# The second layer of an MLP by positions in more chunks, and halves of positions that alternate by the weights' rows

### What does this kernel compute?

```python
D_MODEL, SEQ, D_FF_2 = 1024, 512, 4096

def _sqrelu_mlp(h, w1, w2):
    u = jax.nn.relu(h @ w1)
    return (u * u) @ w2

def second_block(x, ...):
    h = x
    for i in range(2):
        hn = _rmsnorm(h, mix_norm_g[i])
        h = h + (_retention(hn, ...) if i == 0 else _chunk_attention(hn, ...))
        h = h + _sqrelu_mlp(_rmsnorm(h, mlp_norm_g[i]), mlp_w1[i], mlp_w2[i])
    return _rmsnorm(h, final_norm_g)
```

### Which lines change?

Three of the four chunks of mlp0 (`BY_ROWS_FIRST = 3`) take the second layer by positions, into `acc`; the last goes by columns, as before. `turn_back` transposes `acc` on TensorE in two parts of 16 transposes, one behind the product t3 of the third chunk, one behind the first unit of the fourth, and VectorE adds them to `x`. Quarters of `w2` of mlp0 lie in the two raw slots ("lent") instead of in `work`, where `acc` is now, so that the next loads into these slots, those of attention among them, wait for the quarters' conversion. In both MLPs a product by positions no longer does one half of the positions with all four row tiles of the weights and then the other half: it does tiles 0 and 1 for both halves, then tiles 2 and 3 for both. ScalarE may convert a weight block ahead of the wait for a unit's end where that block and the one two before go by positions.

```diff
+BY_ROWS_FIRST = MLP_CHUNKS - 1
...
-        in_mlp = [down_0[:, :], part(2048, 2048), part(4096, 2048), part(0, 2048)]
-        in_ffn = [down_0[:, :], raw[:, 1, :], raw[:, 0, :], part(0, 2048)]
+        quarters = [down_0[:, :], raw[:, 1, :], raw[:, 0, :], part(0, 2048)]
...
+        def in_rows(turn):
+
+            return turn >= rows_turn or 0 <= turn - ffn_turns < BY_ROWS_FIRST
+
         def by_rows(b):
 
-            return b >= rows_from and plan[b] in QUARTERS
+            return plan[b] in QUARTERS and in_rows(turn_of(b))
...
-                    for r in range(7):
+                    lent, turn = begins(f) - len(QUARTERS), rows_turn - 1
+                    sp.wait_ge(t2_made, 4 * turn + 2)
+                    sp.wait_ge(t3_made, 2 * (turn + 1))
+                    sp.wait_ge(w_lo, lows[2 * (lent + QUARTERS.index("b22")) + 2])
+                    att_load(0)
+                    sp.wait_ge(w_lo, lows[2 * (lent + QUARTERS.index("t3")) + 2])
+                    for r in range(1, 7):
...
-                if f == "mlp1":
+                if f in ("mlp0", "mlp1"):
+                    m = int(f[-1])
+
                     def up(i, b):
-                        load(w1[1], 0, KT, i * 1024 + 256 * b, 256)
+                        load(w1[m], 0, KT, i * 1024 + 256 * b, 256)
 
                     for i in range(MLP_CHUNKS):
-                        turn = rows_turn + i
+                        turn = first_turn(f) + i
                         here = begins(f) + 11 * i
                         for b in range(0 if i == 0 else 2, 4):
                             up(i, b)
                         if i == 0:
                             sp.wait_ge(unit_done, 2 * begins(f))
-                            load_quarter(w2[1], i, 0, turn, 0, 0)
-                            load_quarter(w2[1], i, 3, turn, 1, 0)
...
+                            load_quarter(w2[m], i, 0, turn, 0, 0)
+                            load_quarter(w2[m], i, 3, turn, 1, 0)
                         sp.wait_ge(w_lo, lows[2 * (here + 2) + 2])
-                        load_quarter(w2[1], i, 2, turn, 1, 1)
+                        load_quarter(w2[m], i, 2, turn, 1, 1)
                         sp.wait_ge(w_lo, lows[2 * (here + 3) + 2])
-                        load_quarter(w2[1], i, 1, turn, 0, 1)
+                        load_quarter(w2[m], i, 1, turn, 0, 1)
+                        if i == MLP_CHUNKS - 1 and f == "mlp0":
+                            continue
...
-            def quarter_rows(kind, turn, half, banks_of):
-
-                def weights_ready(rows):
-                    if kind in ("t2", "t4"):
-                        pe.wait_ge(t_lo, 4 * turn + (1 if kind == "t2" else 3) + rows)
-                    else:
-                        pe.wait_ge(w_lo, low(1 + rows))
+            def quarter_rows(kind, turn, banks_of):
 
                 back = {"b11": 4, "b21": 4, "t2": 8}.get(kind, 2)
-                pe.wait_ge(unit_taken, c.unit.value(1 - back))
                 w = weights(c.unit.n // 2 % 2, 512)
-                bank = banks_of["a" if kind in IN_A else "c"][half]
                 opens, ends = kind in ("b11", "b21", "t1"), kind in ("b21", "b22", "t4")
                 ready = {"b11": a11_ready, "b21": a12_ready, "t4": a12_ready}.get(kind, s_ready)
-                for k in range(4):
-                    if half == 0:
-                        if k % 2 == 0:
-                            weights_ready(k // 2)
-                        pe.wait_ge(ready, 4 * turn + k + 1)
-                    positions = [t[:, P * half:P * (half + 1)] for t in operand(kind, k)]
-                    mm = product(ps[:, bank, :], positions, [t[:, k, :] for t in w], opens and k == 0, ends and k == 3)
-                    if half == 1 and k == 1:
+                steps = [(rows, half) for rows in range(2) for half in range(2)]
+                if kind == "t4" and turn == rows_turn + MLP_CHUNKS - 1:
+                    steps.sort(key=lambda step: step[1])
+                for rows, half in steps:
+                    if half == 0 and kind in ("t2", "t4"):
+                        pe.wait_ge(t_lo, 4 * turn + (1 if kind == "t2" else 3) + rows)
+                    elif half == 0:
+                        pe.wait_ge(w_lo, low(1 + rows))
+                    bank = banks_of["a" if kind in IN_A else "c"][half]
+                    if rows == 0:
+                        pe.wait_ge(unit_taken, c.unit.value(1 + half - back))
+                    for k in (2 * rows, 2 * rows + 1):
+                        if half == 0:
+                            pe.wait_ge(ready, 4 * turn + k + 1)
+                        positions = [t[:, P * half:P * (half + 1)] for t in operand(kind, k)]
+                        mm = product(ps[:, bank, :], positions, [t[:, k, :] for t in w], opens and k == 0, ends and k == 3)
+                    if rows == 1:
+                        mm.then_inc(unit_done, c.made(unit_done))
+                    elif half == 1:
                         mm.then_inc(half_used, c.made(half_used))
-                mm.then_inc(unit_done, c.made(unit_done))
-                c.unit.n += 1
+                c.unit.n += 2
 
...
-                    pe.wait_ge(x_read, ST)
+                    pe.wait_ge(x_read, 3 * ST)
...
+            def turn_back(part, turn):
+
+                if part:
+                    pe.wait_ge(x_read, ST)
+                    pe.wait_ge(unit_taken, c.unit.value(-1))
+                else:
+                    pe.wait_ge(t_lo, 4 * turn + 4)
+                    pe.wait_ge(unit_taken, c.unit.value(-2))
+                for b in range(4):
+                    for d in (2 * b, 2 * b + 1):
+                        for p in range(2):
+                            at = 256 * (d % 2) + P * p
+                            mm = nc.tensor.transpose(ps[:, 4 + b, at:at + P], acc[:, 2 * part + p, P * d:P * (d + 1)], ident[:, :])
+                    mm.then_inc(x_turned, c.made(x_turned))
+
             def seven_products(turn):
 
                 n = c.unit.n
                 banks_of = {"a": (n % 4, (n + 1) % 4), "c": ((n + 2) % 4, (n + 3) % 4)}
                 for kind in QUARTERS:
-                    for half in range(2):
-                        if turn >= rows_turn:
-                            quarter_rows(kind, turn, half, banks_of)
-                        else:
+                    if in_rows(turn):
+                        quarter_rows(kind, turn, banks_of)
+                    else:
+                        for half in range(2):
                             quarter(kind, turn, half, banks_of)
                     if turn == rows_turn + TURN_X_IN and kind in ("t3", "t4"):
                         turn_x(int(kind == "t4"), turn)
+                    if turn == ffn_turns + BY_ROWS_FIRST - 1 and kind == "t3":
+                        turn_back(0, turn)
...
-                        for _ in range(4 if first else 0, 8):
+                        for u in range(4 if first else 0, 8):
                             unit8(X)
+                            if u == 0 and f == "mlp0" and i == BY_ROWS_FIRST:
+                                turn_back(1, first_turn(f) + i - 1)
...
-                    if place.turn is None and halves >= 2 * rows_from and halves % 2 == 0 and not held:
+                    if place.turn is None and halves >= 4 and halves % 2 == 0 and not held:
                         b = halves // 2
                         if by_rows(b) != by_rows(b - 2):
                             held.append(b)
                             continue
-                        if by_rows(b):
-                            act.wait_ge(half_used, [by_rows(before) for before in range(b - 1)].count(True))
...
+            def rows_passed():
+
+                place = c.of[w_hi]
+                b = place.n // 2
+                if place.turn is not None or place.n % 2 or not 2 <= b < n_blocks or not (by_rows(b) and by_rows(b - 2)):
+                    return False
+                act.wait_ge(half_used, [by_rows(before) for before in range(b - 1)].count(True))
+                return True
+
             def after_unit():
+                ahead = rows_passed()
+                if ahead:
+                    convert()
                 act.wait_ge(unit_done, c.next(unit_done))
                 c.unit.n += 1
-                convert()
+                if not ahead:
+                    convert()
...
                         if turn == rows_turn + TURN_X_IN + 1:
+                            act.wait_ge(x_read, 4 * ST)
+                        if turn == ffn_turns + BY_ROWS_FIRST:
                             act.wait_ge(x_read, 2 * ST)
...
+            def add_back(part):
+
+                for b in range(4):
+                    dve.wait_ge(x_turned, c.next(x_turned))
+                    tiles = x[:, 2 * b:2 * b + 2, 256 * part:256 * (part + 1)]
+                    V.tensor_tensor(tiles, tiles, ps[:, 4 + b, :].rearrange("p (d c) -> p d c", d=2), ALU.add).then_inc(
```

(19 more changed lines are left out.)

### Where does the old version spend its time?

The page is one execution under the profiler, slowest core; times in us unless marked ns, Lnnn a source line. Parts: engine busy times, 40 slices in busy tenths (PEclk is TensorE's granted clock), DMA queues, the critical chain, the costliest instruction groups (busy, mean ns, idle before and its releaser), DMA issues.

```text
span 1862.6 us, 24027 instructions
## 1 busy us (share of the span) xinstructions
PE 1840.3 (99%) x9444; PEld 1569.4 (84%) x9444; DVE 1133.1 (61%) x1816; ACT 843.1 (45%) x1318; POOL 944.5 (51%) x407
## 2 busy tenths in 40 slices
PE   9999999999999999999999999999999999999998
PEld 7778889898888888888889898998888887888886
DVE  6987775775776333433565445457777766454546
ACT  5345343342354233332454545355666645443544
POOL 5673466475443434333448566574222327674755
PEclk9999999999999999999999999999999999999999
DMA  5222414424232222222243232403333332423221
GB/s 187 91 91 68 153 51 155 151 76 151 68 113 68 91 91 91 68 91 90 83 165 114 68 136 68 136 28 99 101 101 110 103 101 80 136 78 126 91 91 57
DMA packets 142764, 187.10 MB, mean 100 GB/s; under 512 B 4000, under 2 KB 102576, under 8 KB 142528
## 3 DMA queue, kind: packets, MB, share of 16 engines
q1 hardware_dynamic: 135392, 172.76, 28.1%
q10 hardware_dynamic: 7264, 12.86, 2.4%
HBM read 179.28 MB, written 6.33 MB: 100 GB/s over the span
## 4 chain that ended last, share of the span: by engine, by line
PE 80%; DVE 9%; ACT 3%; issue 1%; POOL 1%; DMA 0%; ACTq 0%; DVEq 0%
PE ps L688 26%; PE ps L690 26%; PE ps L689 26%; DVE ps L2066 1%; POOL w_lo L667 1%; ACT w_hi L1198 1%; DVE work L2408 1%; DVE diagonals L1734 1%; DVE xl L1760 0%; DVE probs_t_lo L2427 0%; PE ps L1077 0%; DVE work L2421 0%; PE ps L1011 0%; DVE work L2004 0%; DVE q_hi L2398 0%
## 5 line engine op out<-in xcount | busy, mean ns | idle before, releaser
L667 POOL TENSOR_TENSOR w_lo<-raw,w_hi 128x1024 fp32r<-128x1024 f32 x244 | 591.1, 2431 | 754.9 <-ACT w_hi L1198 754.9
L688 PE MATMUL ps<-xh,w_hi 128*128 128x512 f32 x1408 | 554.0, 393 | 4.9 <-DVE xl L1760 2.7
L690 PE MATMUL ps<-xh,w_lo 128*128 128x512 f32 x1408 | 548.2, 389 | 0.0
L689 PE MATMUL ps<-xl,w_hi 128*128 128x512 f32 x1408 | 548.2, 389 | 0.0
L1198 ACT ACTIVATE w_hi<-raw 128x1024 fp32r<-128x1024 f32 x262 | 273.2, 1057 | 427.9 <-PE ps L690 397.6
L688 PEld LDWEIGHTS ps<-xh,w_hi 128*128 128x128 f32 x1408 | 264.4, 188 | 64.4 <-issue 8.0
L689 PEld LDWEIGHTS ps<-xl,w_hi 128*128 128x128 f32 x1408 | 264.4, 188 | 55.3 <-issue 1.9
L690 PEld LDWEIGHTS ps<-xh,w_lo 128*128 128x128 f32 x1408 | 264.3, 188 | 55.3
L688 PE MATMUL ps<-hid_hi,w_hi 128*128 128x256 f32 (+1 forms) x688 | 228.3, 332 | 1.8 <-DVE hid_lo L2010 0.7
L690 PE MATMUL ps<-hid_hi,w_lo 128*128 128x256 f32 (+1 forms) x688 | 227.1, 330 | 0.0
L689 PE MATMUL ps<-hid_lo,w_hi 128*128 128x256 f32 (+1 forms) x688 | 227.0, 330 | 0.0
(11 more groups left out here) (272 smaller groups left out, 3095.8 us busy)
## 6 DMA issues: line engine op xcount, KB each, us to landing
raw<-in_mlp_w_dram SPq DMA_DIRECT2D x40, 1024.0 KB, 5.4
raw<-in_ret_w_in_dram SPq DMA_DIRECT2D x24, 1024.0 KB, 5.2
work<-in_mlp_w_dram SPq DMA_DIRECT2D x16, 1024.0 KB, 5.7
raw<-in_att_w_in_dram SPq DMA_DIRECT2D x12, 1024.0 KB, 5.5
raw<-in_w_gate_dram SPq DMA_DIRECT2D x11, 1024.0 KB, 5.3
raw<-in_w_up_dram SPq DMA_DIRECT2D x11, 1024.0 KB, 5.5
raw<-in_w_in_dram SPq DMA_DIRECT2D x9, 1024.0 KB, 5.1
raw<-in_ret_w_out_dram SPq DMA_DIRECT2D x8, 1024.0 KB, 5.1
```

What stands on the lines that cost most here:

```text
L667: nc.gpsimd.tensor_tensor(half_of(wl[:, b % 2, :], b, half), half_of(source, b, half), half_of(wh[:, b % 2, :], b, half).bitcast(F32), ALU ...
L688: nc.tensor.matmul(o, a[0], b[0], start=first, stop=False, skip_group_check=True)
L689: nc.tensor.matmul(o, a[0], b[1], start=False, stop=False, skip_group_check=True)
L690: return nc.tensor.matmul(o, a[1], b[0], start=False, stop=last, skip_group_check=True)
```

### How fast was the old version?

| | before |
|---|---|
| time, median of 3 | 1864.22 us (1864.22 to 1864.34) |
| the profiled execution's own time | 1864.35 us |
| span of the profile | 1862.6 us |
| TensorE matmul busy | 1840.3 us, 99% of the span |
| VectorE / ScalarE / GpSimd busy | 61% / 45% / 51% |
| share of TensorE in the chain that ended last | 80% |
| granted TensorE clock | 0.999 of full speed |

### What happened to the run time?

About level: a run takes 0.43% more time than it did.

| | before | after |
|---|---|---|
| time, median of 5 | 1864.22 us (1864.03 to 1864.48) | 1872.49 us (1872.33 to 1872.89) |
| span of the profile | 1862.6 us | 1870.7 us |
| TensorE matmul busy | 1840.3 us, 9444 matmuls | 1838.5 us, 8972 matmuls |

The changed kernel is slower: ratio 1.0043, 95% interval 1.0031 to 1.0056, 8.3 us. The trace agrees: a matmul's record lasts 0.39 us where the next matmul starts after 0.23, and TensorE's busy time fell by 1.8 us while the kernel became 8.3 us longer.

What follows compares the result with a forecast made beforehand. TensorE was taken to bound the kernel. A 3.0 us net gain, against up to 5.4 us lost to waits, put the sum between 4.6 us less and 2.4 us more; predicted 1864.8 us, range 1859.6 to 1867.6.

Steps and rivals of the forecast that it cites:

- this wait: At t1's second half, TensorE waits for VectorE's read of b21's second half: about 1 us in each of seven chunks.
- the far end of its sum: Whole kernel, slow end of the forecast: the loss of 5.4 us shows in full, 2.4 us more.
- half of that if VectorE comes a little sooner: At b21's bank: if VectorE comes a little sooner, only half of the 5.4 us loss shows.
- The old wait that the alternation takes away: Second MLP, between the last unit's end and t1's first half: about 0.4 us a chunk removed by alternating halves.
- The gain by positions: Second layer of three first-MLP chunks: half-products take 2.72 us instead of 2.88, gaining 2.2 us a chunk, 6.7 in all.
- The transposes: First MLP, 32 added on TensorE to restore the layout by features: two lots of 16 cost about 3.7 us.
- The lent slots: Raw slots lent in the first MLP: claimed to cost nothing, as between chunks of the second MLP.

### Why was the prediction wrong?

The forecast was no change to speak of, 1864.8 us and at most 1867.6; the kernel took 1872.49 us, against 1864.22 before.

- **The main cause is VectorE's order of work at the product t1** (the third of the seven products of an MLP's second layer, right behind b21). With the two halves of the positions alternating, t1's second half writes its PSUM bank 1.36 us after b21 ends instead of 2.72, and VectorE reads b21's second half out of that bank only after a subtraction of 2.36 us (t2's). TensorE waited for it once in each of the seven chunks by positions, 7.5 us idle in all. With the read put ahead of the subtraction, and nothing else, the changed kernel took 1862.88 us, 9.6 less; with the alternation alone undone it took 1864.78; with the alternation alone added to the second MLP of the kernel before, that one took 1869.86 against 1864.33.
- **The prediction had this wait; the step that failed is its size and its place in the sum.** It put about 1 us in each of seven chunks, against 0.4 removed in four, a net loss of 5.4 us, at the far end of its sum, allowed "half of that if VectorE comes a little sooner", and forecast 1864.8 us, 1.8 us short of that end. Nothing in the rows let VectorE come sooner, as the read stands behind the subtraction in the program, and it did not: in the second MLP's second chunk it was done with the bank 13.17 us behind the start of its read of the last unit, before (1661.95 - 1648.78) and after (1665.73 - 1652.56). The wait showed in full in every chunk, and it was bigger: one step between two matmuls took 1.41 us and the next 0.34 where 0.23 is usual, 1.29 us a chunk and some 9 in seven.
- **The old wait that the alternation takes away came out right in sum, by luck.** It was put at 0.4 us in each of the second MLP's four chunks, 1.6 us. With the read put first, the second MLP took 311.14 us from its first unit to the last matmul (1540.83 to 1851.97) against 312.76 before (1541.84 to 1854.60), 1.6 less; but 0.8 of that came in the first chunk and about 0.3 in each of the others. Why those gained 0.3, where the old wait had been 0.44 by the steps, was not traced to an end.
- **Two terms were missing.** In the last chunk the alternation makes t3's first half end 1.36 us later, and VectorE, which works on the finished positions between the last adds, came late to all that follows: 1.1 us more behind the last matmul. With t3 half by half in that chunk, the kernel with the read already put first went from 1862.88 to 1861.53 us. And the first MLP's first chunk by positions waits 1.12 us for b21's low weights, 1.39 us by the steps (1.51 and 0.34 us): ScalarE converts b11 as a whole block there, behind the raw blocks, and GpSimd makes b11's low part and the difference t1 ahead of b21's. The second MLP's first chunk had a like wait before, 1.16 us, which the trace put down to "issue"; the forecast read the waits of a later chunk alone. This last term was read from the traces; no run took it away.
- **The gain by positions was nearly right.** It was put at 2.2 us a chunk, from 2.88 and 2.72 us a half. In the kernel with the read put first, which has no wait at t1, the first MLP's second chunk took 81.80 us from end to end on VectorE's timeline (1019.96 to 1101.76) against 83.86 by columns (1020.47 to 1104.33), 2.06 us less.
- **The transposes were right**: about 3.7 us forecast, 1.76 + 1.77 measured. They take back more than half of the 6.2 us that three such chunks could gain.
- **The lent slots (the raw slots in which the first MLP's quarters lie) cost nothing that shows, as forecast.** With the alternation undone and lent slots and transposes left in, the kernel was at the time before, 1864.78 against 1864.33 us; gain and transposes cancel there, so that this alone would not settle it. But the stretch with the attention stage, whose loads wait for these slots, took as long as before: from the first MLP's last unit to the second's first unit it was 310.11 us before (1231.73 to 1541.84) and 310.12 in the changed kernel (1234.84 to 1544.96). No run took the lent slots alone away.

### What carries over to other kernels?

Another order of matmuls over two banks changes no work, but it moves when each bank is written next: set the end of the last read beside the next write for each bank, and where another operation stands ahead of the read on the reading engine, count the wait in full: here 1.36 us to the next write and 2.36 us of subtraction made some 9 us in seven chunks. The Trainium skill, "Perfetto Trace Analysis", section "Optimization Strategy", says to find the gaps on the bottleneck engine, see what they wait for, and make that start sooner; here that was one step moved on an engine busy 61% of the time, and the time fell by 9.6 us. That section also says that the same gap repeated can mean too little buffer space; here the gap of 1.02 us disappeared with the same banks, by the order of the reader alone.

### What did the runs show that had not been expected?

A wait of TensorE cost more here than the idle time in its record: 1.02 us idle stood for 1.29 us of lost steps, since a matmul's record (0.39 us) reaches 0.16 us beyond the start of the next, and the second matmul after the wait came 0.11 us late. The granted clock was 0.998 of full speed in the changed kernel and 0.999 before; the kernel before at 0.998 took at most 1864.74 us, so the 8.3 us are not the clock's.
